# Pool adds pair sums into one chained sum in six norms, and TensorE adds three terms there instead of five

## The diff under test

It applies to the "ffn" and "ple" norms of blocks 0, 1 and 3. Pool, after the pair sums of squares 0+1, 2+3 and 4+5, adds the second and the third into the first (two more adds for each norm). TensorE takes square 6, square 7 and then the chained sum, three matmuls in place of five, all of them at the later place, and none after units 6 and 7. The norms of blocks 2 and 4, and "mix" and "fin", stay as they were.

```diff
+def chained(kind, b):
+
+    return kind in ("ffn", "ple") and b not in (2, LASTB)
 
         def terms(kind, b):
             pairs = NORMS[kind, b][0]
+            if chained(kind, b):
+                return [("sq", 6), ("sq", 7), ("pair", 0)]
             out = [("pair", m) for m in range(pairs)] + [("sq", k) for k in range(2 * pairs, 8)]
...
                     if what == "pair" and kind == "fin":
                         w.wait_ge(dve_done, DVE("pair", kind, b, m))
+                    elif what == "pair" and chained(kind, b):
+                        w.wait_ge(pool_done, POOL("chain", kind, b, 2))
                     elif what == "pair":
...
-                        if oc > 5:
+                        if oc > 5 and not chained("ffn", b):
                             ones("ffn", b, 1)
...
-                        if oc > 5:
+                        if oc > 5 and not chained("ple", b):
                             ones("ple", b, 1)
...
                             e.tensor_tensor(out=sq_at(kind, b, 2 * m), in0=sq_at(kind, b, 2 * m),
                                             in1=sq_at(kind, b, 2 * m + 1),
                                             op=ALU.add).then_inc(pool_done, POOL.tick("pair", kind, b, m))
+                            if m and chained(kind, b):
+                                w.wait_ge(pool_done, POOL("pair", kind, b, m))
+                                e.tensor_tensor(out=sq_at(kind, b, 0), in0=sq_at(kind, b, 0),
+                                                in1=sq_at(kind, b, 2 * m),
+                                                op=ALU.add).then_inc(pool_done, POOL.tick("chain", kind, b, m))
```

## The program it belongs to

```python
def rmsnorm(x, g):
    y = x * lax.rsqrt(jnp.mean(x * x, axis=-1, keepdims=True) + EPS)
    return y * g

h = rmsnorm(r, g_mix);  proj = h @ w_in            # columns u | B | C | h
r = r + concat([y_pool, y_conv]) @ w_out           # y_pool, y_conv: pooling and short conv of proj
h2 = rmsnorm(r, g_ffn)                             # the norm called "ffn" below
up = causal_dwconv(h2 @ w_up); a, v = split(up)
r = r + (silu(a) * v) @ w_down
gate = sigmoid(rmsnorm(r, g_ple) @ w_ple_gate)     # the norm called "ple" below
r = r + gate * (p @ w_ple_proj)
y = rmsnorm(r, g_final)
```

## The kernel as it stood

| What | us |
|---|---|
| Median of 3 executions | 823.62 (823.51 to 825.2) |
| The profiled execution | 823.77 |
| Its span on the slowest core | 822.0 |
| PE busy | 794.4 (97%) |
| DVE, ACT, POOL busy | 556.9, 352.7, 305.7 |
| Share of the chain that ended last: PE | 86% |
| of it, the ones matmuls (L605) | 3% |
| Mean granted TensorE clock, all cores | 0.993 to 0.994 |

### One profiled run, no edit

The page is one execution under the profiler, slowest core; times in us unless marked ns, Lnnn a source line. Parts: engine busy times, 40 slices in busy tenths (PEclk is TensorE's granted clock), DMA queues, the critical chain, the costliest instruction groups (busy, mean ns, idle before and its releaser), DMA issues.

```text
span 822.0 us, 12671 instructions; the slowest of 8 cores (821.1 to 822.0 us)
## 1 busy us (share of the span) xinstructions
PE 794.4 (97%) x4140; PEld 774.1 (94%) x4140; DVE 556.9 (68%) x821; ACT 352.7 (43%) x580; POOL 305.7 (37%) x397
## 2 busy tenths in 40 slices
PE   4899999999999999999999999999999999999994
PEld 3799999999999999999999999999999999999993
DVE  3477746877655775577755668686787876677466
ACT  2523334545302542455546665325553142345464
POOL 2110115264412443244434565214265155255452
PEclk9999999999999999999999999999999999999998
DMA  9854352453361435334354318794567966656534
GB/s 260 249 153 119 104 141 86 121 154 127 131 227 62 125 81 154 103 106 143 111 156 128 120 53 237 218 251 119 162 205 214 305 190 168 199 173 198 168 107 166
DMA packets 36062, 129.28 MB, mean 157 GB/s; under 512 B 4224, under 2 KB 6912, under 8 KB 35232
## 3 DMA queue, kind: packets, MB, share of 16 engines
q0 software_dynamic: 30928, 107.38, 44.4%
q1 hardware_dynamic: 5072, 21.10, 8.2%
HBM read 119.44 MB, written 9.88 MB: 157 GB/s over the span
## 4 chain that ended last, share of the span: by engine, by line
PE 86%; DVE 6%; DMA 3%; issue 2%; ACT 2%; DVEq 0%; POOL 0%; ACTq 0%; POOLq 0%
PE PS L581 68%; PE PS L567 14%; DVE SCR L1164 4%; PE PS L605 3%; DMA WS<-wst 2%; PE PS L734 2%; DVE H L1010 1%; DMA R<-xT 1%; DVE R L1010 0%; PE PS L643 0%; DVE SCR L1034 0%; ACT SCR L902 0%; DVE SCR L1025 0%; ACT PS L806 0%; ACT SCR L937 0%
## 5 line engine op out<-in xcount | busy, mean ns | idle before, releaser
L581 PE MATMUL PS<-H,WS 128*128 128x418 f32 (+3 forms) x2560 | 494.7, 351 | 0.7 <-ACT SCR L834 0.5
L581 PEld LDWEIGHTS PS<-H,WS 128*128 128x128 f32 x2560 | 477.8, 188 | 8.2 <-issue 2.7
L1164 DVE SCALAR_TENSOR_TENSOR SCR<-PS,VEC,SCR 128x832 f32<-128x832 f32 (+3 forms) x288 | 247.2, 872 | 74.0 <-ACT SCR L902 57.6
L1356 POOL TENSOR_TENSOR GB<-SCR 128x832 fp32r<-128x832 f32 (+3 forms) x72 | 112.2, 1558 | 201.3 <-DVE SCR L1164 119.2
L1298 POOL DMA_DIRECT2D WS<-wst x204 | 111.8, 552 | 188.0 <-PE PS L581 109.8
L902 ACT ACTIVATE SCR<-PS,VEC 128x832 f32<-128x832 f32 (+3 forms) x144 | 125.1, 875 | 115.1 <-PE PS L581 114.8
L581 PE MATMUL PS<-GB,WS 128*128 128x416 f32 (+1 forms) x712 | 138.4, 350 | 0.0
L581 PEld LDWEIGHTS PS<-GB,WS 128*128 128x128 f32 x712 | 132.9, 188 | 0.8
L567 PE MATMUL PS<-GB,WS 128*128 128x416 f32 (+1 forms) x488 | 95.2, 350 | 0.6 <-DVE SCR L1164 0.6
L567 PEld LDWEIGHTS PS<-GB,WS 128*128 128x128 f32 x488 | 90.7, 188 | 1.9 <-issue 1.3
L1010 DVE SCALAR_TENSOR_TENSOR H<-R,VEC,PS 128x416 fp32r<-128x416 f32 (+1 forms) x104 | 61.4, 638 | 44.7 <-ACT PS L820 44.7
(11 more groups left out here) (75 smaller groups left out, 382.3 us busy)
## 6 DMA issues: line engine op xcount, KB each, us to landing
WS<-wst POOLq DMA_DIRECT2D x188, 512.0 KB, 5.7
yT<-R SPq DMA_DIRECT2D x4, 1664.0 KB, 9.2
WS<-wst POOLq DMA_DIRECT2D x16, 384.0 KB, 4.5
R<-xT SPq DMA_DIRECT2D x2, 1664.0 KB, 12.3
R<-xT SPq DMA_DIRECT2D x6, 416.0 KB, 7.6
R<-xT SPq DMA_DIRECT2D x3, 832.0 KB, 11.6
GB<-pT POOLq DMA_DIRECT2D x5, 416.0 KB, 4.7
SCR<-xT SPq DMA_DIRECT2D x1, 1664.0 KB, 13.9
```

The source lines that it names most:

```text
L581: ins = e.matmul(PS[:, homes.bank[name] + bi, 0:BN[c] + halo], lhs[:, k, :], rhs(c, k), start=k == 0, stop=k == nk - 1)
L1164: e.scalar_tensor_tensor(out=scr(A, S), in0=psv(bk, S, 2 - d, n + 2 - d), scalar=vcol(FW + 44 * (2 - d) + c), in1=scr(A, S), op0=ALU.mult, ...
L1356: e.tensor_tensor(out=g_wide(S, j - PARTS[pi][0]), in0=scr(A, S), in1=scr(V, S), op=ALU.mult).then_inc(pool_done, POOL.tick("g", j, S))
```

## Forecast, written ahead of the run

TensorE was taken to bound the kernel where the change acts. 823.62 - 2.28 (twelve matmuls) + 0.2 (late sums in the middle norms) = 821.5 us, 0.25% faster; range 820.8 to 822.6 us in 8 cases of 10.

## Timing with the edit

The kernel needs nearly the same time, 0.23% less.

The changed kernel takes 822.02 us, the median of 10 executions, against 823.69 us of the kernel before in 10. The ratio is 0.9977, with a 95% interval of 0.9967 to 0.9987, so it is faster by 0.23%, or 1.9 us (1.1 to 2.7). The profiled execution took 821.78 us.

The account below looks back on a forecast made before the run.

Parts of the forecast that it names:

- That one matmul holds TensorE for 0.19 us: In six norms, two ones matmuls fewer each, 0.19 us apiece: 12 x 0.19 = 2.28 us saved.
- That a matmul taken from the middle moves everything behind it forward: PE is busy 90% or more in all slices but the first two and last, so removed matmuls advance what follows.
- That Pool's chain is free in blocks 0 and 3 and about 0.1 us late in the two middle norms: Pool's twelve 1.08 us sums cost nothing unless late; block 1's "ple" sum ends about 437.1 or 437.2, PE wants it at 437.20.
- I allow 0.1 us for each of the two middle norms, 0.2 us in all: Allowance for PE waiting on Pool's chained sum in the two middle norms, 0.2 us added to the forecast time.
- pacing by VectorE: A stage behind, paced by VectorE or the weight stream, takes part of the gain back; within 0.2%, chance 0.29.
- The way to slower: Pool's waits or slower adds make both middle sums 2 us later; PE stands 4 us, about 825.4 us; slower chance 0.05.
- faster by over 0.2%: Outcome class for the whole kernel's time, given chance 0.66.

## Review

### Why the prediction was right, and what it mis-sized

The main cause of the gain is that TensorE does twelve ones matmuls fewer. Four findings show it. With the matmuls only moved, all five terms kept, the kernel took 0.9998 of the time before, that is nothing. With three terms in place of five and Pool's chained adds left out, so that two pair sums are missing from the sum, it took 0.9969. With Pool's adds put beside the five terms, it was not slower (0.9987), and the stretches to the ends of the two middle norms kept their length of 13.06 us. And in the trace each of the six norms that was changed ends earlier by 0.08 to 0.39 us, 1.84 us together.

- That one matmul holds TensorE for 0.19 us, so that two are 0.38 us in each norm: right. Where nothing else waits, the stretches that end in a chained norm are shorter by 0.33 to 0.39 us.
- That a matmul taken from the middle moves everything behind it forward, because PE is busy throughout: right as to the outcome, but not for that reason everywhere. Behind the middle block of tile 0 (block 1), PE waits for a chain that starts when that block's ones group ends: root, VectorE's apply, its adds for the next block, squares, pair sums. With the group put four matmuls, 0.76 us, later, the stretch from its end to the end of the next norm in "ffn" kept its 11.80 us, and PE stood idle 0.35 and 0.18 us in it. There the gain counts because the group itself ends sooner.
- That Pool's chain is free in blocks 0 and 3 and about 0.1 us late in the two middle norms: right in its mechanism. It costs 0.10 us in "ffn" and 0.13 us in "ple", the difference to the kernel without the chain. That it is no more in "ple" is partly luck: PE came to the terms 0.16 us later than forecast, for another reason (next point). Pool's third pair sum starts 10.2 us behind the end of block 0's norm in both kernels (434.17 and 432.53 on core 4), so the sum comes no sooner for a faster PE. Had PE not been held up, it would have waited for the sum about 0.29 us (an estimate, 0.13 + 0.16).
- "I allow 0.1 us for each of the two middle norms, 0.2 us in all": this is the term that was mis-sized. The six norms gave 1.84 us and not the 2.28 us of twelve matmuls, so 0.44 us went. Of them 0.23 are the late chain; 0.16 are a wait for VectorE at the start of ple's block 2, where PE, without the two singles, asks 0.38 us earlier for a PSUM bank that VectorE has still to empty (with the matmuls only moved, and no chain, the same pause of 0.27 us in the weight loads stands there). About 0.05 us are spread over the other norms. The prediction named pacing by VectorE as what could shrink the gain, but put no size for it into the sum.
- One loss was not foreseen: 0.22 us before the "fin" norm of block 3 and 0.07 us behind it. Pool starts two adds 0.30 us later there; this is so in the changed kernel, with the chain put beside five terms, and with the middle groups put later, and not with three terms and no chain, though PE is ahead there too. So it goes with Pool's twelve more instructions; why Pool stands still at that place is open.
- The way to slower, middle sums 2 us late, did not come about: Pool's chain adds took about 1.08 us each, as its pair sums do.

Together: 2.28 us, less 0.44 and 0.29, is 1.55 us within the program, beside a measured 1.9 us (1.1 to 2.7 by the interval) and a forecast of 2.1. The measured 0.23% agrees with the forecast "faster by over 0.2%", but its interval, 0.13% to 0.33%, reaches to both sides of 0.2%: that the kernel is faster is shown, that it is faster by over 0.2% is not.

### What to carry to other kernels

Where the matrix engine is the limit, small reductions on it can be worth moving to an idle engine, and a first estimate of the gain is read off directly: the slot of one matmul times their count (here 2.28 us, against a measured 1.9). The gain has to be followed to the next consumer: a faster engine asks sooner for whatever the others free just in time, here a PSUM bank, and a sum made by a slower engine in a chain of adds is late first in the block that is tightest. Giving a late producer more time by moving its consumer back is worth it only if nothing hangs on the consumer's end.

### What the runs showed of the hardware that was not expected

Pauses of about 0.3 us that seem to belong to a place in an engine's instruction stream: Pool's adds at one place started 0.30 us late in all three kernels with twelve more instructions on Pool, and two pauses of VectorE, 0.46 and 0.25 us of idle time in the kernel before, were gone in the one kernel with more waits on VectorE. The DMA queue of instructions (queue: packets, MB, share) reads, for the kernel with three terms and no chain,

```profile
q14 instruction: 27, 0.22, 0.1%
```

and for the changed one

```profile
q14 instruction: 28, 0.23, 0.1%
```

One packet more goes with the three kernels that show the late Pool adds. That the pauses are fetches of instructions is argued from this and not shown; no run took one away by itself. The Trainium skill, "CRC Debugging", section "Comparing the Two Runs", calls queue 14 the one by which the sequencers refill their instructions, which would fit; no run here shows what such a refill stops.
